# Nine ones-products before the first gate product, plain first spreads, six bias tiles, and an early weight pair in the finish

**Trace summary.** One profiled execution on the slowest core, in us unless ns is written; L12 is line 12 of the kernel. 1 busy time (PEld: TensorE's weight loads), 2 busy tenths in 40 slices (PEclk: granted clock), 3 DMA queues, 4 the chain that ended last, 5 costly groups with the idle time before them and its releaser, 6 DMA issues. The chain is left out here.

```text
span 463.9 us, 7414 instructions; the slowest of 8 cores (454.2 to 463.9 us)
## 1 busy us (share of the span) xinstructions
PE 436.4 (94%) x2705; PEld 370.8 (80%) x2705; DVE 331.2 (71%) x625; ACT 217.7 (47%) x404; POOL 67.6 (15%) x98
## 2 busy tenths in 40 slices
PE   1777999999999999999997998999999999999997
PEld 0315468788888899888886885689989999999997
DVE  1368549939859989876733568745389999998962
ACT  3315044606211476334214445645588786877730
POOL 0000020000000100125004762450201110111000
PEclk9997989999999999999999999999999999999999
DMA  7879976805214888946464997505697777788501
GB/s 196 290 211 298 327 223 202 235 0 182 92 39 143 243 305 251 330 128 235 146 223 119 147 211 231 171 2 182 214 284 282 268 270 272 249 295 252 204 1 52
DMA packets 28707, 92.84 MB, mean 200 GB/s; under 512 B 3124, under 2 KB 6068, under 8 KB 28672
## 3 DMA queue, kind: packets, MB, share of 16 engines
q1 hardware_dynamic: 28080, 90.54, 63.0%
q0 software_dynamic: 592, 1.84, 1.4%
HBM read 90.41 MB, written 1.96 MB: 199 GB/s over the span
## 5 line engine op out<-in xcount | busy, mean ns | idle before, releaser
L897 DVE SCALAR_TENSOR_TENSOR pj_mod_acc<-raw_slices,keep_csilu,pj_mod_acc 128x512 f32<-128x512 f32 x70 | 52.6, 751 | 16.4 <-DMA raw_slices<-in_stream 10.5
L264 DVE TENSOR_TENSOR low_slices<-raw_slices,high_slices 128x512 fp32r<-128x512 f32 x58 | 36.3, 687 | 0.8 <-ACT high_slices L257 0.8
L283 DVE TENSOR_TENSOR late_low_slices<-more_raw_slices,late_high_slices 128x1024 fp32r<-128x1024 f32 x27 | 32.1, 1217 | 5.0 <-ACT late_high_slices L276 4.5
L257 ACT ACTIVATE high_slices<-raw_slices 128x512 fp32r<-128x512 f32 x58 | 33.1, 627 | 3.4 <-PE pj_spare L292 1.1
L283 DVE TENSOR_TENSOR late_low_slices<-raw_slices,late_high_slices 128x1024 fp32r<-128x1024 f32 x25 | 29.9, 1219 | 5.2 <-ACT late_high_slices L276 4.7
L292 PE MATMUL keep_acc<-fi_h,late_high_slices 128*128 128x296 f32 x120 | 30.9, 343 | 0.0
L292 PE MATMUL fi_acc<-fi_h,late_high_slices 128*128 128x296 f32 x120 | 30.8, 343 | 0.0
L276 ACT ACTIVATE late_high_slices<-more_raw_slices 128x1024 fp32r<-128x1024 f32 x27 | 27.3, 1047 | 4.9 <-PE keep_acc L292 2.8
L276 ACT ACTIVATE late_high_slices<-raw_slices 128x1024 fp32r<-128x1024 f32 x25 | 25.7, 1049 | 6.0 <-DMA raw_slices<-in_stream 2.9
L289 PE MATMUL keep_acc<-fi_h,late_low_slices 128*128 128x148 f32 x120 | 27.3, 234 | 1.0 <-DVE late_low_slices L283 1.0
L289 PE MATMUL fi_acc<-fi_h,late_low_slices 128*128 128x148 f32 x120 | 27.2, 233 | 0.0
(11 more groups left out here) (357 smaller groups left out, 1219.6 us busy)
## 6 DMA issues: line engine op xcount, KB each, us to landing
raw_slices<-in_stream SPq DMA_DIRECT2D x113, 512.0 KB, 5.8
more_raw_slices<-in_stream SPq DMA_DIRECT2D x38, 512.0 KB, 6.9
mx_bias<-in_bias SPq DMA_DIRECT2D x8, 384.0 KB, 4.2
tokens<-in_xT SPq DMA_DIRECT2D x4, 640.0 KB, 11.2
tokens<-in_xT SPq DMA_DIRECT2D x4, 384.0 KB, 11.5
keep_mix<-in_x_own SPq DMA_DIRECT2D x1, 592.0 KB
mx_state<-in_start SPq DMA_DIRECT2D x1, 516.0 KB, 5.7
out_new_state<-mx_state SPq DMA_DIRECT2D x1, 516.0 KB
```

The lines of the kernel that those rows point to most:

```text
L257: act.activation(self.parts(i)[0], raw, ACT.Copy).then_inc(self.hi_act, 1)
L264: dve.tensor_tensor(lo, self.raw_at(PLACE["w", i]), hi.bitcast(F32), ALU.subtract).then_inc(self.lo_dve, 1)
L283: eng.tensor_tensor(lo, self.raw_at(PLACE["w", LATE_PAIRS[q]], 2), hi.bitcast(F32), ALU.subtract).then_inc(self.late_lo, 1)
L897: dve.scalar_tensor_tensor(out=to, in0=raw, scalar=csilu[:, k:k + 1], in1=to, op0=ALU.mult, op1=ALU.add).then_inc(w.mod_used, 1)
```

**Starting point.**

| | before |
|---|---|
| time, median of 3 runs | 462.78 us (461.56 to 464.59) |
| the profiled execution's own time | 466.11 us |
| span of its slowest core (core 1) | 463.9 us; the others 454.2 to 460.4 us |
| TensorE busy in the span | 436.4 us, 94% |
| VectorE, ScalarE, GpSimd busy | 331.2, 217.7, 67.6 us |
| mean granted clock of core 1 | 0.985 |
| longest waits of TensorE after 35 us | 2.57 us (ends 38.67), 1.90 us (ends 253.53), 1.01 us (ends 347.52) |
| end of the last product before the first of them | 36.09 us |
| one plain fp32 product 128x128 with 148 columns (L1433 to L1435, from start to start) | 0.25 us |
| ScalarE: end of its last piece of the second h; its next piece begins | 339.04 us; 340.38 us |

**Task.**

```python
def layer(x, cvec, attend, latent, st_f, st_b, ...):
    sh1, sc1, g1, sh2, sc2, g2 = adaln(cvec, w_mod, b_mod)          # silu(c) @ w_mod + b_mod, cut in six
    h = rmsnorm(x, norm1_g) * (1 + sc1) + sh1                        # "the first h"
    out, ak, av, st_f, st_b = mixer(h, w_in, ...)                    # h @ w_in; 8-head attention with a
    x = x + g1 * out                                                 # relative bias; 4-head bidirectional mLSTM
    h = rmsnorm(x, norm2_g) * (1 + sc2) + sh2
    x = x + g2 * conv_ffn(h, w_up, conv_w, conv_b, w_down)           # up, width-3 conv, silu gate, down
    return x, ak, av, st_f, st_b
```

**Modification.** Four edits. (1) In `project`, TensorE makes nine 128x128 products of ones with ones, into a bank that the gates overwrite, before it waits for the first h. (2) In `mix`, the spread of turn 1 is a plain fp32 product too, which waits neither for the rounded rows nor for their low part; the table of rounded pickers has one entry fewer. (3) There are six bias tiles instead of three, so six are loaded at the start of `mix`, ahead of the next weights, and the rest wait for tile n - 6. (4) In the finish, the first slice pair of up block 2 is split before the shifts are added to block 0 and not after. Beside these, pairs of semaphores are merged in one (`normed` takes over `scaled`, and so on) with the counts moved by 8 or 4; the waits stay the same ones.

```diff
+        IDLE = 9
...
             first, rest = range(KT // 2), range(KT // 2, KT)
+            for n in range(IDLE):
+                pe.matmul(rows[:, 0:P], ones[:, :], ones[:, :], start=True, stop=True)
             pe.wait_ge(mod_read, 2)
...
+        BIAS = 6
...
-        bias = [sb(f"mx_bias{j}", [P, KEYS]) for j in range(3)]
+        bias = [sb(f"mx_bias{j}", [P, KEYS]) for j in range(BIAS)]
...
-            for n in range(3):
+            for n in range(BIAS):
                 load_bias(n)
...
-            for n in range(3, TURNS):
+            for n in range(BIAS, TURNS):
                 load_bias(n)
...
-                if n == 0:
-                    pe.matmul(bank(0, 0, NR), pick[:, 0, :], rows[:, :], start=True, stop=True).then_inc(bc_done, 1)
+                if n < 2:
+                    pe.matmul(bank(0, n, NR), pick[:, n, :], rows[:, :], start=True, stop=True).then_inc(bc_done, 1)
                     return
-                if n == 1:
+                if n == 2:
                     pe.wait_ge(rows_low_set, 1)
-                pe.wait_ge(exact_set, min(n, 2) + 1)
-                if n >= 2:
-                    pe.wait_ge(bc_read, n - 1)
-                    pe.wait_ge(dm_done, n - 1)
-                pe.matmul(bank(0, n, NR), pick_exact[:, n - 1, :], rows_high, start=True, stop=False)
-                pe.matmul(bank(0, n, NR), pick_exact[:, n - 1, :], rows_low, start=False, stop=True).then_inc(bc_done, 1)
+                pe.wait_ge(exact_set, min(n, 3))
+                pe.wait_ge(bc_read, n - 1)
+                pe.wait_ge(dm_done, n - 1)
+                pe.matmul(bank(0, n, NR), pick_exact[:, n - 2, :], rows_high, start=True, stop=False)
+                pe.matmul(bank(0, n, NR), pick_exact[:, n - 2, :], rows_low, start=False, stop=True).then_inc(bc_done, 1)
...
+            w.late_act(act, next_pairs(0)[:1])
             for b in range(U):
                 if b:
                     take_lows(b)
                     silu(b - 1)
+                    w.late_act(act, next_pairs(b)[:1])
                 else:
                     add_shifts()
-                w.late_act(act, next_pairs(b)[:1])
                 centre(b)
...
+            w.late_low(dve, next_pairs(0)[:1])
             for b in range(U):
                 add_lows(b)
                 if b:
                     gate(b - 1)
-                w.late_low(dve, next_pairs(b)[:1])
+                    w.late_low(dve, next_pairs(b)[:1])
                 sides(b)
                 w.late_low(dve, next_pairs(b)[1:])
```

More of the change, by code:

```diff
@@ L387, in project @@
         rstd_done = sem("pj_rstd_done")
-        far_squared = sem("pj_far_squared")
-        far_added = sem("pj_far_added")
         far_summed = sem("pj_far_summed")
@@ L397, in project @@
         mod_read = sem("pj_mod_read")
-        scaled = sem("pj_scaled")
         h_hi = sem("pj_h_hi")
-        far_hi = sem("pj_far_hi")
-        h_lo_near = sem("pj_h_lo_near")
-        h_lo_far = sem("pj_h_lo_far")
+        h_lo = sem("pj_h_lo")
         soft_in = sem("pj_soft_in")
@@ L463, in _ @@
                 pool.dma_start(to, io[name]).then_inc(small_in, 16)
-            pool.wait_ge(h_lo_near, KT)
+            pool.wait_ge(h_lo, KT)
             pool.wait_ge(far_summed, 1)
@@ L565, in gates_near @@
                     w.wait_low(pe, k // 4)
-                pe.wait_ge(h_lo_near, k + 1)
+                pe.wait_ge(h_lo, k + 1)
                 gate_product(rows[:, 0:BLK], slice(0, BLK), k, h_near, k == 0, k == KT - 1)
@@ L570, in gates_far @@
             def gates_far(k):
-                pe.wait_ge(h_lo_far, k + 1)
+                pe.wait_ge(h_lo, KT + k + 1)
                 mm = gate_product(rows[:, NEAR:TOK], slice(0, FAR), k, h_far, False, k == KT - 1)
@@ L580, in far_sums @@
                 for j in range(KT // 2):
-                    pe.wait_ge(far_added, j + 1)
+                    pe.wait_ge(added, KT // 2 + j + 1)
                     mm = pe.matmul(spare[:, 0:FAR], ones[:, :], far_sum[j], start=(j == 0), stop=(j == KT // 2 - 1))
@@ L768, in high_far @@
             def high_far(k):
-                act.wait_ge(scaled, k + 1)
-                act.activation(h_far[:, k, 0, :], x_far[:, k, :], ACT.Identity, bias=shift_of(k)).then_inc(far_hi, 1)
+                act.wait_ge(normed, KT + k + 1)
+                act.activation(h_far[:, k, 0, :], x_far[:, k, :], ACT.Identity, bias=shift_of(k)).then_inc(h_hi, 1)
             for k in range(KT // 2):
@@ L785, in _ @@
                 if j:
-                    act.wait_ge(far_added, j)
+                    act.wait_ge(added, KT // 2 + j)
                 for a in range(2):
-                    act.activation(far_sq[a], x_far[:, 2 * j + a, :], ACT.Square).then_inc(far_squared, 1)
+                    act.activation(far_sq[a], x_far[:, 2 * j + a, :], ACT.Square).then_inc(squared, 1)
             take_v(0)
@@ L923, in low_near @@
                 dve.wait_ge(h_hi, k + 1)
-                dve.tensor_tensor(h_near[:, k, 1, :], h_now[k % 2], h_near[:, k, 0, :].bitcast(F32), ALU.subtract).then_inc(h_lo_near, 1)
+                dve.tensor_tensor(h_near[:, k, 1, :], h_now[k % 2], h_near[:, k, 0, :].bitcast(F32), ALU.subtract).then_inc(h_lo, 1)
             def scale_far(k):
                 dve.scalar_tensor_tensor(out=x_far[:, k, :], in0=x_far[:, k, :], scalar=gain[:, k:k + 1], in1=rstd[:, NEAR:], op0=ALU.mult, op1=ALU.mult)\
-                   .then_inc(scaled, 1)
+                   .then_inc(normed, 1)
             def low_far(k):
-                dve.wait_ge(scaled, k + 1)
-                dve.wait_ge(far_hi, k + 1)
+                dve.wait_ge(normed, KT + k + 1)
+                dve.wait_ge(h_hi, KT + k + 1)
                 dve.scalar_tensor_tensor(out=h_far[:, k, 1, :], in0=x_far[:, k, :], scalar=shift_of(k), in1=h_far[:, k, 0, :].bitcast(F32),
-                                         op0=ALU.add, op1=ALU.subtract).then_inc(h_lo_far, 1)
+                                         op0=ALU.add, op1=ALU.subtract).then_inc(h_lo, 1)
             def add_far(j):
-                dve.wait_ge(far_squared, 2 * j + 2)
-                dve.tensor_tensor(far_sum[j], far_sq[0], far_sq[1], ALU.add).then_inc(far_added, 1)
+                dve.wait_ge(squared, KT + 2 * j + 2)
+                dve.tensor_tensor(far_sum[j], far_sq[0], far_sq[1], ALU.add).then_inc(added, 1)
             def gain_of(part):
@@ L981, in _ @@
                 add_far(k - KT // 2)
-            dve.wait_ge(h_lo_near, KT)
+            dve.wait_ge(h_lo, KT)
             dve.memset(v_ml[:, :, :, MD:HD], 1.0).then_inc(ones_set, 1)
@@ L1185, in mix @@
         hsq = den[:, 1, :, :]
-        bias = [sb(f"mx_bias{j}", [P, KEYS]) for j in range(3)]
+        bias = [sb(f"mx_bias{j}", [P, KEYS]) for j in range(BIAS)]
         with ExitStack() as early:
-            exact = early.enter_context(nc.sbuf_tensor("mx_exact", [RW, 2 * NR + (N - 1) * P], F32R))
+            exact = early.enter_context(nc.sbuf_tensor("mx_exact", [RW, 2 * NR + (N - 2) * P], F32R))
         rows_high, rows_low = (exact[:, j * NR:(j + 1) * NR] for j in range(2))
@@ L1231, in mix @@
         outs = sem("mx_outs")
-        bias_in = [sem(f"mx_bias_in{j}") for j in range(3)]
+        bias_in = [sem(f"mx_bias_in{j}") for j in range(BIAS)]
         scored = sem("mx_scored")
@@ L1289, in load_bias @@
             def load_bias(n):
-                if n >= 3:
-                    sp.wait_ge(biased, n - 2)
+                if n >= BIAS:
+                    sp.wait_ge(biased, n - BIAS + 1)
                 if n >= 2:
-                    sp.dma_start(bias[n % 3][:, :], rows_of[n - 2, 0:P, :]).then_inc(bias_in[n % 3], 16)
+                    sp.dma_start(bias[n % BIAS][:, :], rows_of[n - 2, 0:P, :]).then_inc(bias_in[n % BIAS], 16)
                 else:
@@ L1599, in _ @@
             act.activation(rows_high, rows[:, :], ACT.Copy).then_inc(exact_set, 1)
-            act.activation(pick_exact[:, 0, :], pick[:, 1, :], ACT.Copy).then_inc(exact_set, 1)
+            act.activation(pick_exact[:, 0, :], pick[:, 2, :], ACT.Copy).then_inc(exact_set, 1)
             spread(0)
@@ L1607, in _ @@
                 if n == 0:
-                    act.activation(pick_exact[:, 1:, :], pick[:, 2:, :], ACT.Copy).then_inc(exact_set, 1)
+                    act.activation(pick_exact[:, 1:, :], pick[:, 3:, :], ACT.Copy).then_inc(exact_set, 1)
                 if n >= 2:
@@ L1731, in add_bias @@
                 dve.wait_ge(scored, n + 1)
-                dve.wait_ge(bias_in[n % 3], 64 if n < 2 else 16 * (n // 3 + (4 if n % 3 < 2 else 1)))
+                dve.wait_ge(bias_in[n % BIAS], 16 * (n // BIAS + (4 if n % BIAS < 2 else 1)))
                 if n >= 3:
                     dve.wait_ge(turned_p, 2 * n - 4)
-                dve.tensor_tensor_reduce(prob[n % 3][:, :], score_bank(n), bias[n % 3][:, :], -1.0, 3e38, ALU.add, ALU.min,
+                dve.tensor_tensor_reduce(prob[n % 3][:, :], score_bank(n), bias[n % BIAS][:, :], -1.0, 3e38, ALU.add, ALU.min,
```

**Forecast.** The prediction took TensorE to bound most of the kernel and summed -0.6 (ones-products), -1.8 (mix), 0 (bias tiles) and +0.8 (finish) to -1.6 us, giving 461.2 us, range 458.6 to 463.9.

**Effect.** New time over old: 1.0053, so slower.

The changed kernel takes 466.87 us (464.0 to 468.82, 13 runs), the kernel before 464.32 us (461.56 to 466.5, 13 runs): ratio 1.0053, 95% interval 1.003 to 1.0075. So it is slower by half a per cent, about 2.5 us. The profiled execution took 465.92 us, with a span of 463.8 us on its slowest core, now core 2. Every ratio is against the kernel before, run in the same session, and leaves out executions in a slower state of the chip, in which the cores of a die show a lower clock.

A forecast was written before the change was run, and what follows sets the result against it.

The forecast's parts named there:

- The finish: End of the kernel: block 0's sides end about 0.8 us later, TensorE's 1.01 us wait grows to about 1.9, +0.8 us.
- The mix: Start of the mix: the second spread no longer waits 1.90 us for the low rows, and the gain stays, -1.8 us.
- The ones-products: Before the gates: nine products delay them about 1.1 us, but the clock rises about 2.6 us sooner, net -0.6 us.
- The bias tiles: Attention turns: none waited for a bias tile, so 0.

**Why the prediction was wrong.**

The prediction was 461.2 us, 1.6 us less than the 462.78 us of before known then; measured were 2.5 us more than before. (The kernel before itself came out at 464.32 us over more runs, which is 1.5 us of the 5.7 us between 461.2 and 466.87.) The main cause of the slowdown is the early pair in the finish (the first slice pair of up block 2, split before the shifts are added to block 0). With that edit undone the kernel took 0.9994 of the time before (0.996 to 1.0029), and with that edit alone 1.0044 (1.0011 to 1.0077); the stretch from the output projection to the end is 143.9 us on all eight cores before and 146.2 us on five of eight with the change.

- **The finish, forecast +0.8 us.** The mechanism was right: VectorE does the early pair before it scales block 0, the sides end later, and TensorE's wait for the second pair was to grow from 1.01 to about 1.9 us. It grew to 1.74. The step that failed is the price of that wait: its growth was counted as its own length only, 0.8 us. On five of eight cores the granted clock fell, to 0.55 to 0.65 over the 3.7 us behind it (on the slowest core 17 records of products where there had been 30), 1.6 us more. Seven products of ones in the wait, which do nothing for the result and leave the pair as late as it was, kept the clock at 1.00 on all cores and brought the stretch back to 144.6 to 144.8 us on all eight; the kernel took 1.0011 (0.9976 to 1.0047) in place of 1.0053 (1.003 to 1.0075). By the Trainium skill, "TensorE: Matmul & The Clock Gate", Part 1, "What's actually happening", a hardware monitor sets the array's clock by how busy TensorE has been, with a half-rate state and a full one; the trace agrees with two levels, as windows of 0.50 and of 1.00 both stand in it, and 0.55 is the mean of a window in which the clock changed. As the time is that of the slowest core, and five cores of eight fall (the slowest of the profiled execution is one of them), the 2.3 us of these cores counts more than the mean of 1.7.
- **The mix, forecast -1.8 us.** The step that failed is that the waits of one core were taken for those of all, and that no load was priced. The waits were read on core 1 alone, where TensorE waited 1.90 us and the second state update 2.17 us; that was the longest of the chip (core 3 waited 0.25 and 0.47 us). From the first state update to the first bias addition the change saved 2.0 us against core 1 of before, but 0.8 us in the mean (27.8 to 27.0 us). And the term that wasn't seen was larger: the first state update now comes 7.1 us after the first spread in place of 5.0, because both loads land later: the causal mask 4.8 us after its issue in place of 3.0, and the start states, for which the first update waits last on all eight cores, 6.6 us in place of 4.4. The stretch became longer by 1.3 us. Both numbers together, +2.1 - 0.8, are that 1.3. With the plain spread alone the kernel took 0.998 (0.995 to 1.0009) of the time before.
- **The ones-products, forecast -0.6 us.** Up to the mix the sign was right (211.1 us became 210.0 in the mean), but the reason given held on three cores only. The forecast read a core whose clock had been down for 0.8 us when the modulation products ended, and had the clock rise 2.6 us sooner for the nine products. For such a core that step failed. On cores 2 and 7 of the changed kernel, where the clock had been down for about 1 us, the gates began 3.8 us after the modulation products in place of 2.6, as forecast, but the clock rose 5.8 us after them where it had risen after 6.0 on the core that was read, and the stretch took 211.9 and 212.0 us: no gain. The gain came from the others. On cores 1, 3 and 4 the clock stayed up (208.5 to 209.4 us). On cores 0, 5 and 6 it fell at about the start of the nine products or within the next 1.1 us and was back 3.2 to 4.5 us after the modulation products, about as soon as forecast (209.2 to 210.9 us). What was missed is what follows at the start of the mix: with the ones-products alone the mask landed after 4.6 us in the mean, six cores' second spread, which in that kernel waits for rows that VectorE makes behind the mask, stood 1.46 to 3.72 us, and on three of them the clock fell to 0.50 behind it; these three took 37.7 to 38.3 us from the first spread to the first bias addition, where before took 35.2 at most, and the kernel took 1.005 (1.0009 to 1.0091). That the ones-products come with later landings is shown; by what way is not. By the Trainium skill, "HBM Reference", "Specifications (TRN2)", two cores share one domain's bandwidth; no run here shows whether that is the way.
- **The bias tiles, forecast 0.** About right for the time: with three tiles in place of six the changed kernel took 1.0061 (1.0021 to 1.0102) of before, with six 1.0053. But that no attention turn waited for a tile held on the core that was read and not on three others, which took 39.3 to 41.6 us from the first bias addition to the output projection where all take 37.3 with six tiles.

Ones-products, plain spread and six tiles together came out at 0.9994, so their losses and gains cancel, and the finish remains as what separates this kernel from before. That is a statement about this combination: with the ones-products as the only edit the kernel lost as much (1.005), by the start of the mix, and the changed kernel without them was not run. The range missed since each term was priced on one core and by the length of the waits alone.

**What to carry to other kernels.**

Price a wait of TensorE at its length and at what the granted clock does behind it: here 1.0 us cost 1.0, and 1.74 us cost 3.3 on five of eight cores. Moving work off one wait can lengthen the next, so follow the mover's whole chain to the next product that TensorE wants. With eight cores and the slowest one timed, read each stretch on all cores before it is counted: a wait seen on one may be an exception, and one that is absent there may cost three others 2 to 4 us. A filler of products whose results nobody reads helped here while the clock was still up; on two cores where the clock had been down for about 1 us, nine of them only held up the real ones, by 1.2 us.

**What was not expected of the hardware.**

- A wait of 1.0 us in the finish left the clock behind it at 1.00 on all eight cores of before and of the three runs without the early pair, and one of 1.74 us brought it down on five of eight cores of the changed kernel, on six of eight with the early pair as the only edit and on five of eight with three bias tiles: the same wait at the same place, by core sometimes with and sometimes without.
- Products whose results nobody reads held the clock as well as real ones: none of eight cores fell with the wait filled (0.18 us of it left).
- The same two loads, issued at the same place, landed later by half (the mask after 3.0 us in the mean in the three kernels without ones-products, one core at 468.0 us left out, and after 4.4 to 4.8 us in the five kernels with them), and stayed so with fewer bias loads behind them.
